# A transformer layer with routed experts: router logits summed inside the output projection, rows gathered per 32-slot block, residual subtractions on VectorE

**Profiler page.** The page is one execution under the profiler, slowest core; times in us unless marked ns, Lnnn a source line. Parts: engine busy times, 40 slices in busy tenths (PEclk is TensorE's granted clock), DMA queues, the critical chain, the costliest instruction groups (busy, mean ns, idle before and its releaser), DMA issues.

```text
span 2306.2 us, 40236 instructions
## 1 busy us (share of the span) xinstructions
PE 1815.4 (79%) x17038; PEld 1428.8 (62%) x17039; DVE 859.9 (37%) x1284; ACT 698.6 (30%) x952; POOL 377.2 (16%) x120
## 2 busy tenths in 40 slices
PE   5899999999987999999896776665556566655689
PEld 5688888888875888888775443333333333333367
DVE  1454465435533454544445322222222122222264
ACT  3355455544554343334331110000000000000063
POOL 7454454535443000000001000000000000000000
PEclk9999999999998999999996898888898888889899
DMA  7444434443422555555571899999999999999973
GB/s 155 110 129 127 109 103 115 110 120 97 109 92 82 192 193 190 193 191 194 202 291 46 347 426 424 426 427 426 426 426 426 426 426 426 426 426 427 426 289 108
DMA packets 256837, 593.05 MB, mean 257 GB/s; under 512 B 29450, under 2 KB 168970, under 8 KB 223242
## 3 DMA queue, kind: packets, MB, share of 16 engines
q1 hardware_dynamic: 256778, 592.19, 68.8%
HBM read 590.06 MB, written 2.10 MB: 257 GB/s over the span
## 4 chain that ended last, share of the span: by engine, by line
PE 48%; DMA 36%; DVE 6%; ACT 4%; DVEq 2%; ACTq 2%; issue 1%; POOL 1%; SPq 0%
DMA ring<-in_w_e_down 34%; PE bank L662 20%; PE bank L469 12%; PE bank L870 4%; PE bank L812 3%; DVEq L1242 2%; DVE ring L1367 1%; PE bank L587 1%; DVE mo L1361 1%; ACT ring L924 1%; ACT wh L924 1%; DMA ring<-in_w_in 1%; ACT L924 1%; PE bank L787 1%; PE bank L590 1%
## 5 line engine op out<-in xcount | busy, mean ns | idle before, releaser
L787 PE MATMUL bank<-ring,mo 128*32 128x128 f32 x8192 | 327.8, 327 | 262.6 <-DMA ring<-in_w_e_gate 131.4
L787 PEld LDWEIGHTS bank<-ring,mo 128*32 128x32 f32 x8192 | 282.3, 132 | 345.5 <-DMA ring<-in_w_e_gate 167.5
L924 ACT ACTIVATE wh<-ring 128x2048 fp32r<-128x2048 f32 x156 | 298.5, 1913 | 266.6 <-DMA ring<-in_w_in 143.1
L405 POOL TENSOR_TENSOR wl<-ring,wh 128x2048 fp32r<-128x2048 f32 x68 | 314.3, 4632 | 312.5 <-ACT wh L924 312.5
L1609 DVE TENSOR_TENSOR x_tok<-x_tok,bank 128x512 f32<-128x512 f32 x256 | 158.7, 681 | 497.0 <-PE bank L776 497.0
L469 PE MATMUL bank<-xh,wh 128*128 128x256 f32 x1088 | 292.0, 304 | 9.0 <-POOL xl L411 9.0
L924 ACT ACTIVATE mo<-bank 128x256 f32<-128x256 f32 (+3 forms) x201 | 68.2, 348 | 749.7 <-PE bank L799 338.1
L469 PE MATMUL bank<-xl,wh 128*128 128x256 f32 x1088 | 274.1, 288 | 0.0
L1436 DVE TENSOR_TENSOR wl<-ring,wh 128x2048 fp32r<-128x2048 f32 x80 | 183.3, 2292 | 232.7 <-ACT wh L924 232.7
L469 PEld LDWEIGHTS bank<-xh,wh 128*128 128x128 f32 x1088 | 213.5, 196 | 15.9 <-POOL xl L411 9.2
L469 PEld LDWEIGHTS bank<-xl,wh 128*128 128x128 f32 x1088 | 214.2, 197 | 2.4 <-issue 1.9
(11 more groups left out here) (337 smaller groups left out, 2278.7 us busy)
## 6 DMA issues: line engine op xcount, KB each, us to landing
ring<-in_w_e_down SPq DMA_DIRECT2D x64, 2048.0 KB, 26.7
ring<-in_w_e_gate SPq DMA_DIRECT2D x64, 2048.0 KB, 24.0
ring<-in_w_e_up SPq DMA_DIRECT2D x64, 2048.0 KB, 26.1
ring<-in_w_in SPq DMA_DIRECT2D x116, 1024.0 KB, 5.5
ring<-in_w_out SPq DMA_DIRECT2D x16, 1024.0 KB, 5.2
ring<-in_w_ple_gate SPq DMA_DIRECT2D x8, 2048.0 KB, 14.5
ring<-in_w_branch_a SPq DMA_DIRECT2D x8, 1024.0 KB, 5.1
ring<-in_w_branch_b SPq DMA_DIRECT2D x8, 1024.0 KB, 5.2
```

What stands on the lines that cost most here:

```text
L405: pool.tensor_tensor(wl[p][:], slot[p], wh[p][:], ALU.subtract).then_inc(sem("w_lo"), 1)
L787: m = mm(bank[b][32 * j:32 * j + 32, 0:P], xw[:, 8 * (i % 2) + k, :], m_gu[i][:, k, j * P:j * P + P], start=(i % 2 == 0 and k == 0), stop= ...
L924: return act.activation(out, in_, func, **kw)
```

**Old kernel.**

| what | value |
|---|---|
| median of 3 runs | 2312.13 us (2308.57 to 2314.01) |
| the profiled execution: its own time, span of its trace | 2307.7 us, 2306.2 us |
| busy: TensorE, VectorE, ScalarE, GpSimd | 1815.4, 859.9, 698.6, 377.2 us |
| GpSimd's subtraction of a 128x2048 tile (L405, 68 times), mean | 4632 ns |
| the same subtraction on VectorE (L1436, 80 times), mean | 2292 ns |
| DMA over the span | 593.05 MB, mean 257 GB/s |
| DMA from 1300 to 1700 us (experts) | 426 GB/s, share 1.01 |
| TensorE's granted clock from 1300 to 1700 us | 0.88 of full speed |
| the products that gather all slots, by the chain of waits | 1254.5 to 1270.7 us |
| TensorE waits for the low part of x before its first tile | 9.0 us, once |

**Task.**

```python
def hybrid_trunk(x, p, ...):                      # x (1, 256, 2048) f32
    xn = rms_norm(x, mix_norm)
    proj = xn @ w_in                              # (2048, 14864)
    ...                                           # three mixers of 8 heads, head_dim 128
    merged = sigmoid(g_a) * (out_a @ w_branch_a) + sigmoid(g_b) * (out_b @ w_branch_b) \
           + sigmoid(g_c) * (out_c @ w_branch_c)
    x = x + merged @ w_out                        # (2048, 2048)
    h = rms_norm(x, ffn_norm)
    group_logits = h @ w_group + b_group          # 4 groups, the best one is taken
    exp_logits = h @ w_router + b_router          # 32 experts, the best two of the group
    # every token adds weight * (silu(h @ w_gate[e]) * (h @ w_up[e])) @ w_down[e] for its two experts
    # w_gate, w_up (32, 2048, 512), w_down (32, 512, 2048)
    x = x + hierarchical_moe(h, ...)
    return x + sigmoid(rms_norm(x, ple_norm) @ w_ple_gate) * (p @ w_ple_proj)
```

**Modification.**

- The low parts of the mixers' tiles (from the third on) and of the first eight units are subtracted by VectorE, at fixed places among its other work in the loop over heads; GpSimd keeps the first two tiles and x.
- In the first tiles all products with the high part of x come before those with its low part; the small products for the decays are placed between the tiles of the first head.
- While the output projection runs, each finished quarter of x is transposed, scaled by the norm's gain and multiplied by the router; the inverse root mean square is applied to the logits.
- The gather of all 512 slots goes. Each window makes its own 0/1 matrix (256 tokens by 32), gathers its rows with eight products, copies them, transposes them and scales them.
- Odd experts read the first two pieces (gate weights) into two more buffers, in SBUF that the gathered rows and x's low part held. Pieces 4 and 5 of expert 0 and pieces 0 and 1 of expert 1 are loaded among the units of the output projection.
- Every window, not the last of an expert alone, counts its buffers as used, and the loads wait for the number of blocks; TensorE has one loop body per expert.

```diff
-        m_gu = [ring[:, 4096 * i:4096 * i + 4096].rearrange("p (t n) -> p t n", t=8) for i in range(4)]
+        m_flat += [xnT[:, :, :].rearrange("p t s -> p (t s)").rearrange("p (a n) -> p a n", a=1),
+                   mo[:, 4096:8192].rearrange("p (a n) -> p a n", a=1)]
+        m_gu = [m_flat[i][:, 0, :].rearrange("p (t n) -> p t n", t=8) for i in range(8)]
...
-        wpp = hp[:, :].rearrange("p (t n) -> p t n", t=2)
+        wpp = pple
...
+            def expert_piece(i, e, odd=0):
+                if i < 2:
+                    return sp.dma_start(m_flat[i + 6 * odd], weg_v[:, ds(e, 1), i * 4096:i * 4096 + 4096])
+                if i < 4:
+                    return sp.dma_start(m_flat[i], weu_v[:, ds(e, 1), (i - 2) * 4096:(i - 2) * 4096 + 4096])
+                return sp.dma_start(m_down[i - 4], wed_v[:, ds(e, 1), 2 * (i - 4):2 * (i - 4) + 2, :])
...
+                if u in (78, 80):
+                    i = 4 + (u - 78) // 2
                     sp.wait_ge(*event("mT_lo", 8))
-                elif i < 4:
-                    sp.wait_ge(*event("unit_mm", NU - 2 + 2 * (i % 2)))
+                    expert_piece(i, 0).then_inc(sem(f"mfull{i}"), 16)
+                if u in (82, 84):
+                    i = (u - 82) // 2
+                    sp.wait_ge(*event("unit_mm", NG_U))
+                    expert_piece(i, 1, 1).then_inc(sem(f"mfull{i + 6}"), 16)
+            for i in (0, 2, 1, 3):
+                sp.wait_ge(*event("unit_mm", NU - 2 + 2 * (i % 2)))
                 expert_piece(i, 0).then_inc(sem(f"mfull{i}"), 16)
...
-            sp.wait_ge(*event("gathered", KT))
-            sp.dma_start(wpp[:], wpp_v).then_inc(sem("wpp_in"), 16)
-            with sp.Fori(1, NE) as e:
-                for i in range(6):
-                    sp.wait_ge(*event(f"mused{i}", e))
+            sp.dma_start(wpp, wpp_v).then_inc(sem("wpp_in"), 16)
+            sp.wait_ge(*event("jobs", 1))
...
+            def later_pieces(h, odd):
+                e = 2 * h + odd
+                if not (isinstance(h, int) and h == 0):
+                    before = blocks_before(e - 1)
+                    for i in range(2):
+                        sp.wait_ge(*event(f"mused{i}", before))
+                        expert_piece(i, e, odd).then_inc(sem(f"mfull{i + 6 * odd}"), 16)
+                before = blocks_before(e)
+                for i in range(2, 6):
+                    sp.wait_ge(*event(f"mused{i}" if i < 5 else "y_mm", before))
                     expert_piece(i, e).then_inc(sem(f"mfull{i}"), 16)
+            later_pieces(0, 1)
+            with sp.Fori(1, NE // 2) as h:
+                for odd in range(2):
+                    later_pieces(h, odd)
+            before = blocks_before(NE - 1)
+            blocks = before + sp.value_load(jobs[0:1, 0, NE - 1:NE], min_val=0, max_val=7) + 1
             for u in range(NPL):
                 if u < 4:
-                    sp.wait_ge(*event(f"mused{PL_PIECE[u]}", NE))
+                    sp.wait_ge(*event(f"mused{PL_PIECE[u]}", before if u < 2 else blocks))
...
-            lo(2, 2)
-            lo(3, 3)
-            for s in range(8):
-                lo(s % PAIRS, PRO + s)
-            with pool.Fori(1, NH) as h:
-                for s in range(8):
-                    lo(s % PAIRS, 8 * h + s + PRO)
-            for u in range(POOL_UNITS):
-                pool.wait_ge(*event("u_hi", u + 1))
-                pool.tensor_tensor(ul[u % PAIRS], unit_slot[u % PAIRS], uh[u % PAIRS], ALU.subtract)\
-                    .then_inc(sem("u_lo_pool"), 1)
-            for t in range(TT):
-                pool.wait_ge(*event("h_hi", t + 1))
-                pool.tensor_tensor(h_lo[:, t, :, :], h_tok[:, t, :, :], h_hi[:, t, :, :], ALU.subtract)\
-                    .then_inc(sem("h_lo"), 1)
...
-                steps = [(wh[p], x_, k) for k in range(KT) for x_ in (xh, xl)] + [(wl[p], xh, k) for k in range(KT)]
+            def tile(to, p, t, lo, part=0, parts=1):
+                steps = [(w_, x_, k) for w_, x_ in ((wh[p], xh), (wh[p], xl), (wl[p], xh)) for k in range(KT)]
                 n = len(steps) // parts
                 if part == 0:
                     pe.wait_ge(*event("w_hi", t + 1))
                 for i in range(part * n, part * n + n):
                     w_, x_, k = steps[i]
+                    if parts == 1 and i == KT:
+                        pe.wait_ge(*event("x_lo", 8))
                     if i == 2 * KT:
-                        pe.wait_ge(*event("w_lo", t + 1))
+                        pe.wait_ge(*event(*lo))
                     m = mm(to, w_[:, k, :], x_[:, k, :], start=(i == 0), stop=(i == len(steps) - 1))
                 return m
-            pe.wait_ge(*event("x_lo", 8))
+            pe.wait_ge(*event("x_hi", 8))
             for g in range(2):
-                tile(bank[0][:, g * S:g * S + S], g, g).then_inc(sem("tile_mm"), 1)
+                tile(bank[0][:, g * S:g * S + S], g, g, ("w_lo", g + 1)).then_inc(sem("tile_mm"), 1)
...
-            pe.wait_ge(*event("g", 1))
-            mm(bank[7][:, 0:16], cumc, gt[:, 4, :], start=True, stop=True)
-            mm(bank[7][:, 16:32], sufc, gt[:, 4, :], start=True, stop=True).then_inc(sem("gc"), 1)
-            for i in range(8):
-                pe.wait_ge(*event("diag", i + 1))
-                if i >= 2:
-                    pe.wait_ge(*event("diag_bc", i - 1))
-                mm(bank[4 + i % 2][:], ones[:], (cv if i % 2 == 0 else ex)[:, 0:512], start=True, stop=True)\
-                    .then_inc(sem("diag_mm"), 1)
...
-            for q in range(32):
+            for q in range(4):
                 dense(0, q)
+            pe.wait_ge(*event("g", 1))
+            mm(bank[7][:, 0:16], cumc, gt[:, 4, :], start=True, stop=True)
+            mm(bank[7][:, 16:32], sufc, gt[:, 4, :], start=True, stop=True).then_inc(sem("gc"), 1)
+            for q in range(4, 32):
+                dense(0, q)
+                if q % 2 == 1 and q // 2 - 2 < 8:
+                    i = q // 2 - 2
+                    pe.wait_ge(*event("diag", i + 1))
+                    if i >= 2:
+                        pe.wait_ge(*event("diag_bc", i - 1))
+                    mm(bank[4 + i % 2][:], ones[:], (cv if i % 2 == 0 else ex)[:, 0:512], start=True, stop=True)\
+                        .then_inc(sem("diag_mm"), 1)
...
-                    if j == 16 and u < POOL_UNITS:
-                        pe.wait_ge(*event("u_lo_pool", u + 1))
-                    elif j == 16:
-                        pe.wait_ge(*event("u_lo", u - POOL_UNITS + 1))
+                    if j == 16:
+                        pe.wait_ge(*event("u_lo", u + 1))
...
-            pe.wait_ge(*event("head", NH + 1))
+            pe.wait_ge(*event("dn_ort", NH))
...
+            def x1_transposes(n):
+                for t in range(TT):
+                    pe.wait_ge(*event("x1", 2 * n + t + 1))
+                    if n:
+                        pe.wait_ge(*event("x1T", 2 * n - 1 + t))
+                    for j in range(4):
+                        m = pe.transpose(bank[4 + t][:, j * P:j * P + P], x_tok[:, t, (4 * n + j) * P:(4 * n + j) * P + P], ident[:])
+                    m.then_inc(sem("x1T_in"), 1)
+            def part_logits(n):
+                pe.wait_ge(*event("x1T", 2 * n + 2))
+                for k in range(4):
+                    m = mm(bank[6][0:NG + NE, 0:S], wr[:, 4 * n + k, :], x1T[n % 2][:, k, :], start=(n + k == 0),
+                           stop=(n == 2 and k == 3))
+                if n == 2:
+                    m.then_inc(sem("lT_mm"), 1)
+                else:
+                    m.then_inc(sem("lT_part"), 1)
...
+                    if n and j == 1:
+                        x1_transposes(n - 1)
+                    if n and j == 2:
+                        part_logits(n - 1)
+            x1_transposes(3)
+            pe.wait_ge(*event("lT", 1))
             for t in range(TT):
-                for k in range(KT):
-                    m = mm(bank[6][:, t * 36:t * 36 + 36], xnT[:, k, t * P:t * P + P], wr[:, k, :],
-                           start=(k == 0), stop=(k == KT - 1))
+                pe.wait_ge(*event("x1T", 7 + t))
+                logits = bank[7][:, t * 36:t * 36 + 36]
+                mm(logits, lT[:, t * P:t * P + P], ident[0:NG + NE, 0:NG + NE], start=True, stop=False)
+                for k in range(4):
+                    m = mm(logits, x1T[1][:, k, t * P:t * P + P], wr[:, 12 + k, :], start=False, stop=(k == 3))
...
-            pe.wait_ge(*event("sel", 1))
-            pe.wait_ge(*event("h_lo", 2))
-            for k in range(KT):
-                if k >= 4:
-                    pe.wait_ge(*event("gathered", k - 3))
-                for t in range(TT):
-                    mm(bank[2 + k % 4][:], h_hi[:, t, k, :], sel[:, t, :], start=(t == 0), stop=False)
-                    m = mm(bank[2 + k % 4][:], h_lo[:, t, k, :], sel[:, t, :], start=False, stop=(t == 1))
-                m.then_inc(sem("gather_mm"), 1)
...
```

(209 more changed lines are left out.)

42 lines of the change are left out of this document (14 added, 28 removed).

**Effect.** Run time went down by 2.3%.

The changed kernel takes 2259.24 us (median of four runs, 2252.49 to 2260.26) against 2313.07 us before (median of four); the ratio is 0.9765 with a 95% interval of 0.9741 to 0.9788. The trace of the changed kernel spans 2256.9 us against 2306.2 us, 49.3 us less.

| stretch | before | after | difference |
|---|---|---|---|
| start to the first product of the loop over heads | 136.9 | 129.7 | -7.2 |
| loop over heads (seven passes) | 530.9 | 543.0 | +12.1 |
| last head, to the first branch product | 89.4 | 78.9 | -10.5 |
| gates and branches, to the first product of the output projection | 357.9 | 358.1 | +0.2 |
| output projection, to the last addition to x | 89.2 | 98.2 | +9.0 |

A forecast was written before the change was run, and what follows sets the result against it. Each stretch had its own limit: TensorE waiting chiefly for VectorE in the loop, TensorE in the projection, DMA at 426 GB/s in the experts. Terms -25, -12, -20 and -10 us sum to -67 us, so 2245 us; range 2212 to 2282 us.

The forecast's parts named there:

- Loop over heads: Loop over heads: subtractions moved from GpSimd to VectorE make TensorE's two waits for VectorE mostly vanish, about -25 us.
- some 4 us of new waits already taken off: Loop over heads: new waits expected from the change, some 4 us, already counted within the about -25 us.
- Start-up and the seam after the last head: Start-up (a 9.0 us wait for x's low part) and the seam after the last head: another 12 us gained.
- Router and gather: Last addition to x to first expert product: projection about 11 us longer, product some 27 us earlier, 7 back: -20 us.
- Two pieces loaded ahead: Experts' weight stream: two 2 MB pieces loaded ahead take 2 x 4.9 us from it, -10 us.
- Experts: Experts: DMA at 426 GB/s stays the limit; the gather's extra 5 us per expert fit into TensorE's idle time.

**Why the prediction was right on the sum and wrong on the loop over heads.**

The kernel became 54 us faster (2313.07 to 2259.24 us; 49.3 us between the two traces). The main cause is the stretch between the output projection and the experts, in which DMA ran dry: from the last addition to x to the first expert product it fell from 72.4 to 28.8 us. The experts' weights then stream at 426 GB/s and set the end, so that the earlier start arrives at the end. That this is so was shown by a run that made the choice of experts slower by two GpSimd products: the first expert product came 7.2 us later, the stream after it kept its 917.2 us, and the kernel took 2268.93 instead of 2259.24 us.

**Loop over heads, forecast -25 us: wrong, +12.1 us.** The forecast was that GpSimd's subtractions hold up VectorE, that on VectorE they cost about what the held operations lose, that TensorE's two longest waits for VectorE mostly vanish with them, and that some 4 us of new waits come. Its first half was right. GpSimd's subtractions did hold up VectorE: two operations on 256 elements (a scalar-tensor-tensor and, which the forecast took for another one, a tensor-tensor) fell from 4.10 and 4.21 to 0.48 and 0.43 us once GpSimd was out, and TensorE's two waits for them, 23.1 and 7.1 us over the loop, vanished. The Trainium skill, page "SBUF — State Buffer", section "Who interferes with whom", says that a VectorE instruction with two SBUF inputs and a GpSimd instruction that reads SBUF share a read interface, and that the later one is blocked until the other is done. The traces agree: operations on 8 elements with two inputs in SBUF took 3.58 and 4.32 us during GpSimd's products, and a reduction with one input 0.16 us. The step that failed is "some 4 us of new waits already taken off". It was 34.0 us. Eight subtractions of 2.29 us in each pass, put between short operations of a chain, made TensorE wait in three other places: 14.4 us for the softmax rows, 11.6 us for the state's new values and 9.5 us in the rounds of squaring (1.5 us before). That is 35.5 us of waits for VectorE where 31.7 us went. In busy time the new load was nearly paid for, as forecast: in a pass VectorE's rose only from 36.8 to 39.0 us, although eight subtractions, 18.3 us, came in. In waits it was not, and VectorE's queue also stood still ahead of the subtractions, 31.5 us in all, until ScalarE had made their high parts. With the heads' subtractions (and those of two units after them) given back to GpSimd, all else as changed, the loop took 531.8 instead of 543.0 us and the kernel 2249.11 us: this part of the change costs some 11 us, at the places where it stands.

The waits themselves explain only a third of it; the rest is TensorE's granted clock. One pass, cut from the end of one head to the end of the next (window, length, busy time of each engine, granted clock, DMA share, GB/s), first of the kernel before, then two of the changed kernel, whose waits are the same in both:

```profile
287.20:362.42 75.22, 69.50 (x518) 64.32 (x517) 36.81 (x61) 39.91 (x64) 36.92 (x8) 1.00 0.42 111
```

```profile
204.66:283.64 78.98, 72.86 (x518) 67.06 (x517) 39.11 (x68) 39.91 (x64) 0.00 (x0) 0.96 0.40 106
...
439.94:515.74 75.80, 69.66 (x518) 64.25 (x517) 39.03 (x68) 39.92 (x64) 0.00 (x0) 1.00 0.42 111
```

At full clock a pass costs 75.80 us against 75.22 us, 0.6 us more. At a mean clock of 0.96 it takes 78.98 us. Two stretches make the difference between the two passes, each behind a new wait; the first, with the same place of the full-clock pass under it:

```profile
230.30:233.80 3.50, 3.50 (x15) 3.14 (x15) 0.00 (x0) 1.61 (x1) 0.00 (x0) 0.51 0.00 0
```

```profile
466.00:469.40 3.40, 3.40 (x27) 3.24 (x26) 1.70 (x6) 1.95 (x3) 0.00 (x0) 1.00 0.00 0
```

TensorE had waited 2.06 us for VectorE just before, at 229.03 and at 464.30 us. In the first case the granted clock then fell to half (1.2 instead of 2.4 GHz) and 15 products were done in 3.5 us instead of 27 in 3.4 us; in the second it did not. Over six passes the changed kernel loses 10.9 us to the kernel before (467.4 against 456.5 us), of which 6 x 0.6 = 3.5 us at full clock. The other 7.4 us are what passes below full clock lose: some 12.6 us in the changed kernel against 5.2 us in the kernel before, which has such passes too. Why the same wait lowers the clock in one pass and not in another, no run here settles.

**Start-up and the seam after the last head, forecast -12 us together (for a wait of 9.0 us for the low part of x, and the seam): right in kind, -17.7 us.** The start gave 7.2 us. TensorE's wait for the low part of x fell from 9.0 to 4.6 us, after a new one of 3.2 us for the high part; of its waits for VectorE, 3.8 and 2.1 us are gone and 2.4 us are new. The last head gave 10.5 us. Before, it had two waits of TensorE that are gone:

```profile
PE bank L640 <- ACT ring L924: 7.3, 1, 7.3
...
PE bank L662 <- DVE mo L1423: 3.9, 1, 3.9
```

The first was for ScalarE, which now makes the high parts of two units later; 2.3 us of waiting for it are left. The second was for the last head's output, for which TensorE no longer waits before the next units. That these two changes are the cause is read from the waits; no run took them out alone. Giving the heads' subtractions back to GpSimd left the start at 129.5 us and the last head at 78.6 us, so they are not the cause in either place.

**Router and gather, forecast -20 us: right in kind, too small.** The forecast was a projection 11 us longer, a first expert product that all the same comes 27 us earlier, and 7 us given back because the loads restart later. The projection grew by 9.0 us. Behind it three parts shrank. From the last addition to x to the logits 25.5 us became 5.1 us: the transposes don't wait for the norm any more, and three quarters of the products are already done. The choice of experts fell from 20.8 to 13.1 us, a gain the prediction didn't name: in the kernel before GpSimd's two subtractions (9.00 us) for the split rows held VectorE's small operations for 4.44 and 4.07 us. From the choice to the first expert product 26.1 us became 10.6 us, since the gather of all slots is gone and one block's gather takes its place. That is -20.4, -7.7 and -15.5 us, -43.6 us in all and -34.6 us with the longer projection, where the forecast had 27. With the three quarters' products put behind the projection the way from its first product to the first expert product took 126.5 instead of 127.0 us: where they stand is worth nothing, as the projection gets shorter by what comes behind it.

**Two pieces loaded ahead, forecast -10 us, less the 7 us of the later restart counted above, 3 us net: about right.** Two pieces of 2 MB are 9.8 us of the stream. But with eight buffers the first load behind the choice waits until the first up piece is used, and not the first gate piece: it is issued 6.7 us after the first expert product, with six buffers 2.0 us after it. That takes back 4.7 us, where the forecast had 7. With six buffers the stream from the first expert product to the last landing took 922.05 us, with eight 917.18 us: 4.9 us net.

The kernel before took 926.2 us there, another 4.2 us, which the prediction missed. Its first load was issued 5.0 us after the first expert product, 3.0 us later than with six buffers in the changed kernel. Its first gate products ran at nearly half the clock, after TensorE had been idle for 5.07 us; in the changed kernel the block's own gather, in the 6 us before, kept TensorE at work. The other 1.2 us no run accounts for. The two windows, of before and of after:

```profile
1276.67:1284.20 7.53, 6.78 (x132) 6.18 (x132) 0.00 (x0) 0.00 (x0) 0.00 (x0) 0.56 0.55 196
```

```profile
1236.65:1240.35 3.70, 3.70 (x132) 3.50 (x132) 2.25 (x4) 0.00 (x0) 0.00 (x0) 1.00 0.02 4
```

The same gate products take 7.53 us at a granted clock of 0.56 and 3.70 us at 1.00.

**Experts, forecast to stay at the rate of DMA: right.** The extra gather in every block does not show: DMA moves 426 GB/s from 1300 to 2100 us in both kernels.

In sum the forecast had a gain of 25 us in the loop, which lost 12, and of 42 us in everything else, which gave 61. These are errors of 37 and 19 us of opposite sign; that the time came out near the forecast 2245 us is in part luck.

**What to carry to other kernels.**

When transfers set the pace of a long stage, look for the stretch ahead of it in which they have nothing to load: time taken out there reaches the end, here 43.6 us at the price of 9.0 us of longer projection. Work that one engine does in the shadow may hold up another, and taking it away pays only where the held engine is waited for: in the choice of experts it was worth some 8 us, while in the loop over heads the same work, put into the chain of the engine it had held up, cost 11 us more than the hold. Before moving work into a chain of short operations, count the places that are waited for behind each insertion, and what the inserted work must itself wait for, and not the sum of busy time.

**What the runs showed of the hardware that was not expected.**

An operation of VectorE on 8 elements with two inputs in SBUF lasts until the GpSimd operation that it meets ends (3.58 and 4.32 us beside GpSimd's two products of 9.02 us together, against 0.17 us without them), so that GpSimd's cost to a chain of tiny operations is set by GpSimd's instruction and not by theirs. The Trainium skill's page "SBUF — State Buffer", section "Who interferes with whom", says the same of the blocking.

Waits of TensorE of 1.7 to 2.1 us cost more than their length: behind some of them the granted clock is halved, and a pass of the loop with two such stretches took 78.98 us against 75.80 us without one.
